# A decoder layer with top-4 expert routing: an earlier bias load, a scaled identity in the first norm, six products of zeros, and a new order of the expert loop

## The edit

- ScalarE's queue, and no longer SyncE's, issues the loads of the identity and of `ln1`.
- The loads of the bias inputs go ahead of the second group of input weights.
- VectorE scales the identity (128x128) by the row norms, not x (128x1024), and TensorE multiplies x by it: the 20 transposes of x become products.
- TensorE multiplies zeros six times before it waits for the identity.
- The four late merges of branch A, which were divided between the second and the third channel group of the final branch B stage, all come after the second.
- In the expert loop the combine of the previous expert, the transposes of the gather masks, the gather for the next round (now inside the last down product, in every round) and, in the last round alone, the bias products have other places. The two halves of the last unit are waited for apart.

```diff
             for m in range(2):
                 load(X[:, m, :], A["x_prompt"][0, m * 128:(m + 1) * 128, :], f"ld_x{m}")
             load(X[:NB, 2, :], A["x_sample"][:, 0, :], "ld_x2")
-            load(C["ident"], A["c_mats"][:, 0:128], "ld_ident")
-            load(par[P_LN1:P_LN1 + 8, :], row("ln1", 8), "ld_ident")
...
             load_win(0, "b")
-            load_win(1)
-            load(wlora[0:64, 0, :], A["w_decay_up"][0], "ld_lora")
-            load(wlora[64:128, 0, :], A["w_a_up"][0], "ld_lora")
-            load(wlora[:, 1, :], A["w_g_up"][0], "ld_lora")
             load(relb[:32, :], A["rel_bias"], "ld_bias")
             load(hot_p[:32], A["c_hot_p"], "ld_bias")
             load(log_p[:H], A["c_log_p"], "ld_bias")
             load(hot_s[:32], A["c_hot_s"], "ld_bias")
             load(log_s[:64], A["c_log_s"], "ld_bias")
+            load_win(1)
+            load(wlora[0:64, 0, :], A["w_decay_up"][0], "ld_lora")
+            load(wlora[64:128, 0, :], A["w_a_up"][0], "ld_lora")
+            load(wlora[:, 1, :], A["w_g_up"][0], "ld_lora")
...
+            act.dma_start(C["ident"], A["c_mats"][:, 0:128]).then_inc(S_("ld_ident"), 16)
+            act.dma_start(par[P_LN1:P_LN1 + 8, :], A["ln1"].rearrange("l (c p) -> (l c) p", p=128)).then_inc(S_("ld_ident"), 16)
             act.wait_ge(S_("eps"), 1)
...
                     nc.scalar.activation(selgT_e[0], PS[BY][:, 0:256], ACT.Copy)
+                    act.wait_ge(S_("unit_used"), pr * 12 + 17)
                     nc.scalar.activation(selgT_e[1], PS[BY][:, 256:512], ACT.Copy).then_inc(S_("selgT_out"), 1)
-                    gathered(0, pr * 3 + 4, BX)
                     sigmoid(pr * 2 + 1)
                     expert_rows(pr * 2, pr * 12 + 20)
                     act_transposed(pr * 2 + 1)
                     table(ACT.Sqrt, pr * 2 + 2)
+                    gathered(0, pr * 3 + 4, BX)
                     expert_rows(pr * 2 + 1, pr * 12 + 22)
...
+            V.ready(v.memset(qkvT[:, 0, :], 0.0), "zeros", 1)
...
-                V.ready(v.tensor_scalar(XS[:n, m, :], X[:n, m, :], rs1[:n, m:m + 1], None, ALU.mult), "xs", m + 1)
+                V.ready(v.tensor_scalar(XS[:n, m, 0:n], C["ident"][:n, :n], rs1[:n, m:m + 1], None, ALU.mult), "xs", m + 1)
...
                 V.ready(tt(y, y, gT_[:, c, :], ALU.mult), "obT", c + 1)
-                for d in {1: (4, 5), 2: (6, 7)}.get(c, ()):
+                for d in LATE_BRANCH if c == 1 else ():
                     merge("ma", 0, d)
...
+            pe.wait_ge(S_("zeros"), 1)
+            for n in range(WARM):
+                mm(psum("pr0", 256), qkvT[:, 0, 0:128], qkvT[:, 0, 0:256], start=True, stop=True)
             pe.wait_ge(S_("ld_ident"), 32)
             transposes("ln1T", [par[P_LN1:P_LN1 + 8, :]], 8)
             for m in range(NM):
                 pe.wait_ge(S_("xs"), m + 1)
                 for g in range(2):
-                    transposes(f"hT{m}{g}", [XS[:ROWS[m], m, (4 * g + c) * 128:(4 * g + c + 1) * 128] for c in range(4)], ROWS[m])
+                    n = ROWS[m]
+                    give(f"hT{m}{g}")
+                    for c in range(4):
+                        last = mm(psum(f"hT{m}{g}", 4, n)[:, c], X[:n, m, (4 * g + c) * 128:(4 * g + c + 1) * 128], XS[:n, m, 0:n], start=True, stop=True)
+                    done(last, f"hT{m}{g}")
...
             def gate_up(i, e_, pr, landed):
                 for k in range(KD):
                     if e_ and k == 2:
                         act_T(pr * 2 + 1)
                     if e_ and k == 4:
-                        pe.wait_ge(S_("selg"), pr * 4 + 4)
-                        for n in range(4):
-                            last = nc.tensor.transpose(PS[BY][:, n * 128:(n + 1) * 128], selg_e[n // 2][:, n % 2, :], C["ident"])
-                        last.then_inc(S_("selgT_full"), 1)
-                    if e_ and k == 6:
-                        pe.wait_ge(S_("actT_out"), pr * 2 + 2)
-                        pe.wait_ge(S_("sel_next"), pr * 4 + 4)
-                        gather(0, BX)
+                        combine(pr + 1, pr * 2 + 1, selgT_e[1])
...
             def expert_pair(i, pr, landed):
                 gate_up(i, 0, pr, landed)
-                combine(pr + 1, pr * 2 + 1, selgT_e[1])
+                pe.wait_ge(S_("selg"), pr * 4 + 4)
+                for n in range(4):
+                    last = nc.tensor.transpose(PS[BY][:, n * 128:(n + 1) * 128], selg_e[n // 2][:, n % 2, :], C["ident"])
+                last.then_inc(S_("selgT_full"), 1)
                 pe.wait_ge(S_("up"), pr * 2 + 1)
                 pe.wait_ge(S_("ld_ebias"), 64)
                 bias(pr * 2 + 2, pick_e[1], ebias)
                 gate_up(i, 1, pr, landed)
                 pe.wait_ge(S_("selgT_out"), pr + 2)
+                pe.wait_ge(S_("actT_out"), pr * 2 + 2)
                 down(i, 0, landed, range(0, 4))
-                pe.wait_ge(S_("up"), pr * 2 + 2)
-                bias(pr * 2 + 3, pick_e[0], ebias)
+                if i < NE // 2 - 1:
+                    next_bias(pr)
                 down(i, 0, landed, range(4, KD))
-                pe.wait_ge(S_("xgT_out"), pr * 3 + 4)
                 act_T(pr * 2 + 2)
                 combine(pr + 2, pr * 2 + 2, selgT_e[0])
                 pe.wait_ge(S_("actT_out"), pr * 2 + 3)
-                down(i, 1, landed)
+                down(i, 1, landed, range(0, 4))
+                pe.wait_ge(S_("sel_next"), pr * 4 + 4)
+                gather(0, BX)
+                down(i, 1, landed, range(4, KD))
+                if i == NE // 2 - 1:
+                    next_bias(pr)
+
+            def next_bias(pr):
+                pe.wait_ge(S_("up"), pr * 2 + 2)
+                bias(pr * 2 + 3, pick_e[0], ebias)
```

More of the change, by code:

```diff
@@ L55 @@
 SPLIT = (10, 11, 12)
+WARM = 6
 def shape_constants():
@@ L513, in _, with load_pairs @@
             wdn = A["w_down"][0]
-            def load_pairs(count, first, used, halves, least=1):
+            def load_pairs(count, first, used, halves, least=1, last_half="ld_u1"):
                 for i in range(count):
@@ L529, in load_pairs @@
                             sp.wait_ge(S_("half_used"), halves + SPLIT.index(n) + 1)
-                            sp.dma_start(UNIT[n % HOMES][:, 0:2048], parts[:, 0]).then_inc(S_(f"ld_u{n % HOMES}"), 16)
+                            sp.dma_start(UNIT[n % HOMES][:, 0:2048], parts[:, 0]).then_inc(S_(last_half if n == 11 else f"ld_u{n % HOMES}"), 16)
                             sp.wait_ge(S_("unit_used"), used + n + 1)
@@ L539, in _ @@
                 load_pairs(5, sp.snap(t * 10), sp.snap(t * 60), sp.snap(t * 3))
-            load_pairs(1, 30, 180, 9)
+            load_pairs(1, 30, 180, 9, last_half="ld_last_half")
             sp.wait_ge(S_("npass"), 1)
@@ L546, in _ @@
                         load_pairs(5, sp.snap(t * 10), sp.snap(p * (6 * NE) + t * 60), sp.snap(p * 12 + t * 3), HOMES)
-                    load_pairs(1, 30, sp.snap(p * (6 * NE) + 180), sp.snap(p * 12 + 9))
+                    load_pairs(1, 30, sp.snap(p * (6 * NE) + 180), sp.snap(p * 12 + 9), last_half="ld_last_half")
             sp.wait_ge(S_("unit_used"), sp.snap(passes * (6 * NE) + (HOMES + 183 - 6 * NE)))
@@ L981, in first_half @@
                 V.free(tt(hT[:, 0:4, m * 128:m * 128 + n], psum(job, 4, n), parc(P_LN1, 4, n), ALU.mult), job)
+            dve.wait_ge(S_("ld_ident"), 32)
             normalised(0)
@@ L1966, in combine, with unit_landed @@
                         mm(PS[BA[m][g]][:, :], selgT[q, m * 128:(m + 1) * 128], yS[q, :], start=False, stop=False)
-            def unit_landed(n, landed):
+            def unit_landed(n, landed, half):
                 home = n % HOMES
-                transfers = sum(2 if x % 60 in SPLIT else 1 for x in range(home, n + 1, HOMES))
-                pe.wait_ge(S_(f"ld_u{home}"), landed[min(home // 2, 1) + (home > 2)] + 16 * transfers)
+                transfers = sum(2 if x % 60 in SPLIT and x < 6 * NE - 1 else 1 for x in range(home, n + 1, HOMES))
+                if n == 6 * NE - 1 and half == 0:
+                    pe.wait_ge(S_("ld_last_half"), landed[4] + 16)
+                else:
+                    pe.wait_ge(S_(f"ld_u{home}"), landed[min(home, 3)] + 16 * transfers)
             def gate_up(i, e_, pr, landed):
@@ L1997, in gate_up @@
                     if k % 2 == 0:
-                        unit_landed(n, landed)
+                        unit_landed(n, landed, 1)
                     lhs = XG[:, k // 4, k % 4, e_, :]
@@ L2019, in down @@
                     n = 12 * i + 8 + 2 * e_ + k // 4
-                    if k % 4 == 0:
-                        unit_landed(n, landed)
+                    if k % 4 == 0 or n == 6 * NE - 1 and k % 4 == 2:
+                        unit_landed(n, landed, k % 4 // 2 if n == 6 * NE - 1 else 1)
                     lhs = actT[:, k % 4, (k // 4) * 64:(k // 4) * 64 + 64]
@@ L2045, in expert_pair @@
                 pe.wait_ge(S_("actT_out"), pr * 2 + 3)
-                down(i, 1, landed)
```

(4 more changed lines are left out.)

## The program it belongs to

```python
def hybrid_layer(x, ...):
    h = rmsnorm(x, ln1)                       # all weights of one layer
    proj = h @ w_in                           # 1024 x 5376
    q, k, v = ...; rc = ...; gates = ...      # slices of proj
    o_a = attend(q, k, v)                     # dilated window attention with a relative-position bias
    ...                                       # RWKV-7: token shift, decay, state scan, group norm: o_b
    gate_a, gate_b = jnp.split(gates, 2, axis=-1)
    mixed = sigmoid(gate_a) * (o_a @ w_branch_a) + sigmoid(gate_b) * (o_b @ w_branch_b)
    x = x + mixed @ w_out
    x = x + moe(rmsnorm(x, ln2), ...)         # 32 experts, top 4, clamped SwiGLU, d_expert 1024
    return x, ...

def rmsnorm(x, g):
    return x * rsqrt(mean(x * x) + 1e-6) * g
```

## Baseline

| | before |
|---|---|
| median of 3 runs | 1268.12 us (1266.26 to 1268.78) |
| profiled execution, its own time | 1267.43 us |
| span of the profile | 1265.7 us |
| PE busy | 1213.7 us, 96% |
| DMA, from 400 to 780 us | 427 GB/s; PE busy 379.24 of 380 us |
| DMA, from 780 to 1240 us | 427 GB/s; PE busy 432.38 of 460 us |
| DMA, from 340 to 360 us, and from 360 to 400 us | 342 GB/s, 413 GB/s |
| granted TensorE clock, 23.0 to 27.0 us | 1.00 |
| granted TensorE clock, 30.8 to 36.5 us | 0.70 |

### One profiled run, no edit

How to read it: one execution, slowest core, us unless ns; L and a number is a source line. 1 busy time by engine, 2 the same in 40 slices (tenths; PEclk the granted TensorE clock), 3 DMA queues, 4 the chain that set the end, 5 groups by cost and what they waited for, 6 DMA issues and landing times.

```text
span 1265.7 us, 18813 instructions
## 1 busy us (share of the span) xinstructions
PE 1213.7 (96%) x7576; PEld 584.8 (46%) x7576; DVE 327.8 (26%) x641; ACT 275.8 (22%) x523; POOL 93.3 (7%) x74
## 2 busy tenths in 40 slices
PE   6999999999999999999999999999999999899997
PEld 5887789975433333333333333333333333333332
DVE  1046498465511111111111111111111111111112
ACT  3154343320412021111211111120202111121112
POOL 0161003712000000000000000000000000000001
PEclk9999999999999999999999999999999999999999
DMA  9889450168999999999999999999999999999994
GB/s 319 195 270 303 147 188 12 38 219 346 339 390 430 426 428 428 428 426 429 428 424 428 428 426 428 428 427 428 428 423 429 428 428 427 428 428 426 428 426 198
DMA packets 55487, 458.94 MB, mean 363 GB/s; under 512 B 7412, under 2 KB 11164, under 8 KB 29428
## 3 DMA queue, kind: packets, MB, share of 16 engines
q1 hardware_dynamic: 52436, 451.54, 87.3%
q0 software_dynamic: 2192, 6.00, 1.9%
q10 hardware_dynamic: 784, 0.28, 0.1%
HBM read 453.95 MB, written 3.82 MB: 362 GB/s over the span
## 4 chain that ended last, share of the span: by engine, by line
PE 64%; DMA 30%; DVE 3%; ACT 1%; SPq 1%; issue 1%; DVEq 0%; POOL 0%; ACTq 0%; POOLq 0%
DMA ring<-in_w_down 18%; PE ps L2002 18%; PE ps L2025 16%; DMA work<-in_w_down 11%; PE ps L1490 9%; PE ps L1966 4%; PE ps L1926 3%; PE ps L1823 2%; PE ps L1654 2%; DVE work L963 2%; PE ps L1935 1%; PE ps L2013 1%; SPq L397 1%; PE ps L1454 1%; DMA work<-in_c_log_s 1%; PE ps L1810 1%
## 5 line engine op out<-in xcount | busy, mean ns | idle before, releaser
L2002 PE MATMUL ps<-ring,work 128*64 128x512 f32 x1232 | 280.7, 598 | 14.1 <-DMA ring<-in_w_gate_up 13.4
L2002 PE MATMUL ps<-work 128*64 128x512 f32 x816 | 186.0, 598 | 9.8 <-DMA work<-in_w_gate_up 9.4
L2002 PEld LDWEIGHTS ps<-ring,work 128*64 128x64 f32 x1232 | 83.6, 136 | 172.5 <-issue 158.1
L1490 PE MATMUL ps<-work,ring 128*128 128x264 f32 x624 | 145.2, 391 | 0.1
L2025 PE MATMUL ps<-ring,work 128*64 128x512 f32 x624 | 141.2, 596 | 1.5 <-DMA ring<-in_w_down 0.8
L1490 PEld LDWEIGHTS ps<-work,ring 128*128 128x128 f32 x624 | 118.2, 192 | 24.3 <-issue 4.0
L1368 DVE TENSOR_SCALAR work<-ps 128x512 f32<-128x512 f32 x32 | 22.1, 691 | 377.7 <-PE ps L2002 377.7
L2002 PEld LDWEIGHTS ps<-work 128*64 128x64 f32 x816 | 55.6, 136 | 115.9 <-issue 106.8
L2025 PE MATMUL ps<-work 128*64 128x512 f32 x400 | 91.0, 596 | 1.6 <-DMA work<-in_w_down 1.5
L1386 DVE SCALAR_TENSOR_TENSOR work<-work 128x512 f32<-128x512 f32 x32 | 24.0, 751 | 245.7 <-ACT work L815 245.7
L2025 PEld LDWEIGHTS ps<-ring,work 128*64 128x64 f32 x624 | 42.7, 137 | 96.4 <-issue 85.9
(11 more groups left out here) (277 smaller groups left out, 975.3 us busy)
## 6 DMA issues: line engine op xcount, KB each, us to landing
ring<-in_w_gate_up SPq DMA_DIRECT2D x74, 2048.0 KB, 40.2
work<-in_w_gate_up SPq DMA_DIRECT2D x51, 2048.0 KB, 36.3
ring<-in_w_down SPq DMA_DIRECT2D x31, 2048.0 KB, 42.0
work<-in_w_down SPq DMA_DIRECT2D x25, 2048.0 KB, 42.8
ring<-in_w_down SPq DMA_DIRECT2D x16, 1024.0 KB, 35.0
ring<-in_w_in SPq DMA_DIRECT2D x5, 3072.0 KB, 16.7
ring<-in_w_gate_up SPq DMA_DIRECT2D x6, 1024.0 KB, 32.0
ring<-in_w_out SPq DMA_DIRECT2D x2, 2048.0 KB, 11.2
```

The source lines that it names most:

```text
L1490: last_ = mm(psum(job, T), w, hT[:, k, :], start=k == 0, stop=k == KD - 1)
L2002: last = mm(PS[bnk][g * 64:g * 64 + 64, :], lhs, UNIT[n % HOMES][:, w0 + base + g * 512:w0 + base + (g + 1) * 512], start=False, stop=k == ...
```

## On the chip

Run time stayed within half a per cent, down by 0.19%.

| | before | after |
|---|---|---|
| median | 1266.05 us (1264.0 to 1268.79, 20 runs) | 1263.47 us (1262.2 to 1265.96, 20 runs) |
| ratio after to before, 95% interval | | 0.9981 (0.9974 to 0.9987) |
| profiled execution, its own time | 1267.43 us | 1262.20 us |
| span of the profile | 1265.7 us | 1260.4 us |
| PE busy | 1213.7 us, 96% | 1216.4 us, 97% |

The kernel became 2.4 us faster by the ratio (1.6 to 3.3). The two profiled executions differ by 5.2 us, since the one of before took 1.4 us more than the median and the one of after is the fastest of its twenty. So the traces tell where the time lies, and only the runs tell how much it is.

A forecast was written before the change was run, and what follows sets the result against it. The end was taken as set by the weight stream's start, which TensorE's first rounds decide, and by what follows its last units. Terms -4.3 -3.3 +0.3 -1.0 +2.6 = -5.7 us gave 1262.4 us, within 1259.5 to 1265.5.

The forecast's parts named there:

- the bias load: Ahead of the experts: early loading removes the 2.50 us wait and the slow sixteen matmul rows behind it, 4.3 us gained.
- the late merges: Branch stage: last two merges come 3.3 us sooner, the 26 products behind run without a wait, 3.3 us gained.
- The end follows the weight stream: Whole kernel: the end is set by when the weight stream starts and what follows its last units; faster loop body gives nothing.
- The rival: Rival B of the experiments: transfers absorb part of the early gain, the new loop costs nothing; 2.6 us less than before.
- The start: First transposes of x become products: scaled identity about 0.6 us sooner, products 1.3 us dearer over sixteen; 0.3 us lost.
- the zeros: Kernel start: TensorE's products of zeros, given no size of their own, included in the 0.3 us lost.
- Earlier releases of the places for weights in the first rounds: First expert rounds, where transfers ran at 342 and 413 GB/s: earlier releases give perhaps 1 us.
- The end: Behind the last wait for weights: the moved gather and the bias products lose 2.6 us.
- The gather: Last round: its 2.15 us move from ahead of the wait, where work is free, into the last down product.
- The bias products: End of the last round: they add 0.4 us beyond ScalarE's copy.
- the last unit of weights: Last down product: already landed where the gather now stands, so waiting for its halves apart saves nothing.

## Afterwards

### Why the direction was right and the gain forecast twice too large

The forecast was 5.7 us less, from 1268.1 to 1262.4 us; measured are 2.4 us less (1.6 to 3.3), a median of 1263.47 against 1266.05. The time lay in the forecast range, 1259.5 to 1265.5 us, in part by luck: the forecast started from a median of three runs that was 2.1 us above that of twenty, and this took up most of the 3.3 us by which the gain was forecast too large. The mechanism held; several sizes did not.

**The main cause of the outcome.** Two waits of TensorE ahead of the experts went, and what comes earlier there comes earlier at the end: with the changes ahead of the experts alone the kernel took 1262.90 us against 1266.66, 4.7 us less (2.9 to 6.6). The new expert loop gave a part of it back. Alone it made the time 0.8 us more (0.5 less to 2.0 more), and its traced executions show where it loses: a gather of 2.15 us now stands inside the last down product, and from the last wait for weights to the end 26.7 us passed instead of 24.6. With that one gather left out the changed kernel took 5.3 us less than before (3.3 to 7.3). The gain is smaller than forecast chiefly by two terms: the bias load gave 2.4 us alone where 4.3 were forecast, and the late merges gave 1.7 us in the trace where 3.3 were.

**The end follows the weight stream: right.** From 400 to 1240 us the transfers run at 426 to 427 GB/s in both traces, also from 400 to 780 us, where TensorE was busy for 379.24 of 380 us before and for 373.08 after. In eight traced kernels the time from the first expert product to the end of the wait for the first unit of the last down product was 895.1 to 898.3 us, although the first product started anywhere between 338.4 and 344.0 us. The rival, that the transfers absorb part of the early gain and that the loop costs nothing, foresaw 2.6 us both with the old loop and without the last gather. Both intervals exclude it, but narrowly (from 2.9 and from 3.3 us). The traces are clearer: 24.5 and 24.4 us follow that wait in these two kernels, and 26.7 us after the change.

**The bias load was forecast to give 4.3 us, and this was the term that missed most.** Loaded early and alone, it gave 2.4 us (1.0 to 3.8). The forecast took two parts from one trace: the 2.50 us wait, and the time by which the sixteen matmul rows behind it ran slower, 5.52 us at a granted clock of 0.70. It set their time at full clock at about 3.6 us, by which the two parts make 4.4 us and not 4.3; they measured 3.83 us at 1.00, so the second part is 1.7 us. And it counted this part as certain. Three traced kernels have this wait. In two the rows behind it took 5.52 and 5.51 us; in the third, behind a wait of 2.42 us, they took 3.83 us at a granted clock of 1.00. So the wait stood in all three and the slow stretch in two, and the profiled execution of before was one with it, 1.4 us above the median. Whether it goes by the execution or by the 0.08 us between the waits, three traces don't show. The Trainium skill, page "TensorE: Matmul & The Clock Gate", Part 1, says of a kernel's start that the number of slow products changes from run to run; these traces have such a difference at 31 us (5.52, 5.51 and 3.83 us for the same rows).

How often the stretch is slow can be estimated from the mean granted clock of each run, 0.996 and 0.997 in the two traced runs with it. Of the 67 runs of kernels that have the wait 31 show 0.997 or less, and of the 54 runs of kernels without it 7 do. The kernel before was timed in two sets next to the others: in the first, 11 of 23 runs are of this kind and took 1267.9 us in the mean, the other 12 took 1265.4; in the second, 12 of 21 took 1267.3 us and the other 9 took 1266.4. The mean clock also falls with the time at a granted clock of 0.50 at the very end of an execution, so this is rough. By this estimate a third to a half of the executions have the slow stretch, and it is worth 0.6 to 0.8 us on the average, not 1.7.

**The late merges (the last steps of VectorE that the branch products wait for) were forecast to give 3.3 us in the branch stage; the stage gave 1.7.** The forecast took the time by which VectorE finished the merges sooner. TensorE, however, was busy until shortly before: in the trace of before it ran twelve matmul rows, stood 1.4 us, and ran the other 52. Only that idle time, with a few tenths, could be had. Alone, the merges moved the first expert product by 1.5 us; the runs gave 2.3 us (1.0 to 3.7), an interval that holds both sizes, so the smaller one rests on the traces.

**The start was forecast to lose 0.3 us; it lost 0.8.** At the start VectorE now scales the identity and TensorE multiplies x by it, where it transposed x. The forecast's own terms, 1.3 us lost on sixteen full-width products and 0.6 us gained by an earlier scale, make 0.7 us, and it booked 0.3 without a reason; that 0.7 lies near the measured 0.8 is luck, as neither term held. The scaled identity was ready 0.1 us sooner for the first tile of x and 0.3 for the second. The sixteen products took 3.9 us where sixteen transposes took 3.5, 0.4 us more. The forecast forgot the eight products for the 8 decode tokens, whose 16 rows took 1.9 us where 8 transposes took 0.7. Of these 1.6 us the earlier start of the first product gave back 0.4 (7.00 us against 7.40) and a wait of 0.39 us that went gave back the rest. The forecast also took the zeros as nothing, the six products that TensorE does before its inputs are there. Without them the 32 full-width rows took 6.6 us and not 3.9, the first projection started at 15.43 us and not 12.76, and the kernel was 0.9 us faster than before (0.3 slower to 2.0 faster) and not 2.4. The zeros thus pay for the products of the scaled identity; the two together are no gain over the transposes at the first projection, 12.76 us against 11.97.

**Earlier releases of the places for weights in the first rounds were forecast to give 1.0 us; by the traces it may be 1.2.** From the first expert product to the end of the wait for the first unit of the last down product the four traced kernels with the old loop took 896.0 to 898.3 us, the four with the new loop 895.1 to 896.4: means of 896.9 and 895.7. The ranges overlap, and no run shows that the releases are the reason.

**The end was forecast to lose 2.6 us; it lost 2.1.** The gather was sized right, 2.15 us. The bias products behind the last down product, forecast at 0.4 us beyond ScalarE's copy, fill the 0.70 us in which TensorE stood for that copy before, and reach only 0.3 us beyond it; from the final combine on, the end is 0.3 us shorter than before (10.1 us and not 10.4), so nothing is left of them. With the gather left out 24.4 us follow the last wait, and 24.6 before.

The forecast took the last unit of weights as landed already where the gather now stands, so that waiting for its halves apart saves nothing. In the trace of before its last half was issued at 1210.54 us and landed 40.4 us later, at 1250.9 us, only about 0.1 us before the down product needed it. In one of the four traces with the old loop, that of the late merges alone, it came 1.0 us too late and TensorE waited 0.99 us for it. In the changed kernel the gather of 2.15 us hides such a delay. So what the new end costs may be less in some executions; how many, eight traces don't say.

**The sum again, from what was measured.** 2.5 us for the wait, 1.7 for the merges, 0.8 lost at the start, 1.2 for the releases and 2.1 lost at the end make 2.5 us. The slow stretch adds 1.7 us in an execution of before that has it, 0.6 to 0.8 us on the average by the estimate above. That makes 3.1 to 3.3 us, at the upper end of the interval of the runs (1.6 to 3.3, with 2.4 as their value). The two profiled executions alone would have said 5.2 us. What stays open is about a microsecond: the parts timed alone are no more certain than that.

### What to carry to other kernels

Size a removed wait by the idle time in front of the engine that sets the pace, not by how much sooner the other engine is done. Count a slow stretch behind a wait as a chance, not as a fixed gain, until a second trace shows it again. Where the last rounds of a loop wait for transfers, work ahead of the last wait is free as far as it fits into the wait, and work behind it costs its length (here 2.1 us of a 2.15 us gather), unless a later transfer comes late: drop or move whatever the last round does for a round that doesn't come.

### What the runs showed of the hardware

- TensorE's first products ran slow here although the granted clock stands at 1.00 in the rows of both traces: without zeros ahead of them, 32 rows of 128x128 took 6.6 us (206 ns for each), and 3.9 us (122 ns for each) behind 5.5 us of zeros. The Trainium skill, page "TensorE: Matmul & The Clock Gate", Part 1, gives 1.2 GHz for the engine at first and 2.4 GHz after sustained work; the ratio of the two times, 1.7, agrees with most of the rows having run at the lower level.
- Sixteen float32 matmul rows of 8x8 (eight products, for the 8 decode tokens) took 1.9 us, with and without the zeros, where the 8 transpose rows of the same shape took 0.7 us. From the view by shape, of before and then of after:

```profile
L1454 PE MATMUL ps<-work,ring 128*128 128x128 f32 x16 | 3.5, 403 | 0.0
L1454 PE MATMUL ps<-work,ring 8*128 8x8 f32 x8 | 0.7, 204 | 0.0
```

```profile
L1472 PE MATMUL ps<-ring 8*128 8x8 f32 x16 | 1.9, 252 | 0.0
```
